# Feeding both activation parts of a fold product through one 512-column matmul

## The edit

In every fold except the last of layer 1, each product takes the high and the low activations in one matmul of 512 columns against the high weights, into both halves of the bank, and adds low weights x high activations to the second half. Before, these were two matmuls of 256 columns into the first half. The two halves are then added up by VectorE: the copies and quarters take 512 columns, the quarter is put over the copy, and each addition to hT becomes two. The first copy goes to rstd_row instead of tmp. The squares of tiles 1 to 5 are added to sqsum by accumulating transfers that GpSimd issues, instead of by GpSimd itself. The activation tiles lie where they lay; they are only named as one tile of both parts.

```diff
-        fold_hi = at("fold_hi", 56, [P, PLAIN_K, S], F32R)
+        fold_both = at("fold_both", 0, [P, 2, 28, S], F32R)
+        fb_both = at("fb_both", 88, [P, 2, 3, KT, S // 2], F32R)
...
-        copy_1, copy_u, copy_7 = tmp[:, 2, 0:S // 2], tmp[:, 2, S // 2:S], tmp[:, 3, 0:S // 2]
+        copy_1, copy_u, copy_7 = rstd_row[:, 0:S // 2], tmp[:, 2, 0:S // 2], tmp[:, 2, S // 2:S]
...
+        def fold_wide(layer, i):
+            return i < FOLDS - layer
+
+        def fold_sum_copy(layer, i, m):
+            if fold_wide(layer, i):
+                return {1: rstd_row[:, :], 6: tmp[:, 2, :], 7: tmp[:, 3, :]}[m]
+            return {1: copy_1, 6: copy_u, 7: copy_7}[m]
+
+        def fold_moving(m, k):
+            if m in (7, 5, 6):
+                return fb_both[:, :, (7, 5, 6).index(m), k, :]
+            return fold_both[:, :, k + (0 if m in (1, 4) else KT), half(1 if m in (3, 4) else 0)]
...
 # ScalarE
-                        act.wait_ge(fquarter_ready, fold_quarter_at(layer, i - 1, {1: 11, 6: 21, 7: 22}[m]))
+                        act.wait_ge(fold_added, folded(layer, i - 1) - (2 if m == 1 else 1))
...
-                    act.activation(dst, fold_part(layer, i, m), ACT.Copy).then_inc(fcopied, 1)
+                    src = fold_bank(layer, i, m)[:, :] if fold_wide(layer, i) else fold_part(layer, i, m)
+                    act.activation(fold_sum_copy(layer, i, m), src, ACT.Copy).then_inc(fcopied, 1)
...
-                        act.wait_ge(sq_added, (KT - 1) * (norm - 1) + j - 2)
+                        act.wait_ge(square_in, squares_in(layer, j - 2))
...
 # GpSimd
-                for i in range(2, FOLDS):
-                    third_sum(layer, i)
-                    add_squares(norm, 2 * i - 2, max(1, 2 * i - 4))
-                add_squares(norm, KT if layer == 0 else KT - 2, KT - 4)
+                third_sum(layer, 2)
+                square_sums(layer, 1, 2)
+                third_sum(layer, 3)
+                square_sums(layer, 2, 6)
...
+            def square_sums(layer, j0, j1):
+                for j in range(j0, j1):
+                    if j > 1:
+                        pool.wait_ge(square_in, squares_in(layer, j - 1))
+                    pool.wait_ge(sq_ready, 8 * (3 * layer + 2) + j + 1)
+                    pool.dma_start(sqsum[:, :], tmp[:, j % 2, :], accum_op=ALU.add).then_inc(square_in, 16)
...
 # VectorE
-                            dve.wait_ge(sq_added, (KT - 1) * (norm - 1) + 2 * i - 1)
...
-                    dve.tensor_tensor(tmp[:, c // 20, half(1 if c == 22 else 0)], fold_part(layer, i, m), copy, ALU.add)\
+                    src = fold_bank(layer, i, m)[:, :] if fold_wide(layer, i) else fold_part(layer, i, m)
+                    both = fold_sum_copy(layer, i, of)
+                    dve.tensor_tensor(both, src, both, ALU.add)\
                         .then_inc(fquarter_ready, 1)
 
+                def fold_add_wide(i, c):
+                    j = 2 * i + (c == 20)
+                    e = {11: half(0), 20: slice(0, S), 12: half(1)}[c]
+                    out, op = hT[:, j, e], ALU.subtract if c == 20 else ALU.add
+                    if c == 11:
+                        dve.wait_ge(fquarter_ready, fold_quarter_at(layer, i, 11))
+                        parts = [rstd_row[:, half(h)] for h in range(2)]
+                    elif c == 20:
+                        dve.wait_ge(fquarter_ready, fold_quarter_at(layer, i, 21))
+                        out = out.rearrange("p (a t) -> p a t", a=2)
+                        parts = [tmp[:, 2:4, half(h)] for h in range(2)]
+                    else:
+                        dve.wait_ge(fold_done, fold_at(layer, i, 3))
+                        parts = [fold_part(layer, i, 3, h) for h in range(2)]
+                    k = step(dve.tensor_tensor(out, out, parts[0], op))
+                    dve.wait_ge(dve_step, k)
+                    dve.tensor_tensor(out, out, parts[1], op).then_inc(fold_added, 1)
...
 # TensorE
-                        pe.matmul(out, hi[:, w], x_h, start=(k == 0 and (m in (1, 2, 7) or m == 3 and alone)), stop=False,
-                                  skip_group_check=True)
-                        pe.matmul(out, hi[:, w], x_l, start=False, stop=False, skip_group_check=True)
+                        first = k == 0 and (m in (1, 2, 7) or m == 3 and alone)
+                        if fold_wide(layer, i):
+                            pe.matmul(fold_bank(layer, i, m)[:, :], hi[:, w], fold_moving(m, k), start=first, stop=False,
+                                      skip_group_check=True)
+                            out = fold_part(layer, i, m, 1)
+                        else:
+                            pe.matmul(out, hi[:, w], x_h, start=first, stop=False, skip_group_check=True)
+                            pe.matmul(out, hi[:, w], x_l, start=False, stop=False, skip_group_check=True)
                         ins = pe.matmul(out, lo[:, w], x_h, start=False, stop=(k == KT - 1), skip_group_check=True)
```

More of the change, by code:

```diff
@@ L200, in program @@
         act_hi = at("act_hi", 44, [P, FT - PLAIN_K, S], F32R)
-        fold_hi = at("fold_hi", 56, [P, PLAIN_K, S], F32R)
+        fold_both = at("fold_both", 0, [P, 2, 28, S], F32R)
+        fb_both = at("fb_both", 88, [P, 2, 3, KT, S // 2], F32R)
         fb_f = at("fb_f", 88, [P, 3, KT, S // 2])
-        fb_lo = at("fb_lo", 88, [P, 3, KT, S // 2], F32R)
-        fb_hi = at("fb_hi", 112, [P, 3, KT, S // 2], F32R)
         t_lo = at("t_lo", 32, [P, 3, UW], F32R)
@@ L385, in program @@
         mid_ready = sem("mid_ready")
+        square_in = sem("square_in")
         fshi_ready = sem("fshi_ready")
@@ L609, in fold_bank, with fold_part, squares_in @@
             return auxs[e] if (i + layer) % 2 else accs[(F_ACC[layer] + A_DN + e) % 4]
-        def fold_part(layer, i, m):
-            return fold_bank(layer, i, m)[:, 0:S // 2]
+        def fold_part(layer, i, m, e=0):
+            return fold_bank(layer, i, m)[:, half(e)]
+        def fold_wide(layer, i):
[8 more added lines that the diff above has]
+            return fold_both[:, :, k + (0 if m in (1, 4) else KT), half(1 if m in (3, 4) else 0)]
+        def squares_in(layer, j):
+            return 16 * (5 * layer + j)
         def fold_half(m):
@@ L626, in fold_high @@
             if m in (7, 5, 6):
-                return fb_hi[:, (7, 5, 6).index(m), :, :]
+                return fb_both[:, 1, (7, 5, 6).index(m), :, :]
             k, c = fold_half(m)
-            return fold_hi[:, k, c]
+            return fold_both[:, 1, k, c]
         def fold_low(m):
             if m in (7, 5, 6):
-                return fb_lo[:, (7, 5, 6).index(m), :, :]
+                return fb_both[:, 0, (7, 5, 6).index(m), :, :]
             k, c = fold_half(m)
-            return act_lo[:, k, c]
+            return fold_both[:, 0, k, c]
         used, mid = [], [0]
@@ L1038, in fold_copy @@
                     if i:
-                        act.wait_ge(fquarter_ready, fold_quarter_at(layer, i - 1, {1: 11, 6: 21, 7: 22}[m]))
+                        act.wait_ge(fold_added, folded(layer, i - 1) - (2 if m == 1 else 1))
                     else:
                         act.wait_ge(quarter_ready, quarters_at(layer, PAIRS - 1))
-                    dst = {1: copy_1, 6: copy_u, 7: copy_7}[m]
-                    act.activation(dst, fold_part(layer, i, m), ACT.Copy).then_inc(fcopied, 1)
+                    src = fold_bank(layer, i, m)[:, :] if fold_wide(layer, i) else fold_part(layer, i, m)
+                    act.activation(fold_sum_copy(layer, i, m), src, ACT.Copy).then_inc(fcopied, 1)
                 def down_square(j):
@@ L1172, in last_square @@
                 act.wait_ge(fold_added, folded(LAYERS - 1, FOLDS - 2) + added)
-                act.wait_ge(sq_added, (KT - 1) * 5 + KT - 3)
+                act.wait_ge(square_in, squares_in(1, 5))
                 act.activation(tmp[:, j % 2, half(e)], hT[:, j, half(e)], ACT.Square).then_inc(sq_ready, 1)
@@ L1364, in down_sums @@
                 third_sum(layer, 1)
-                for i in range(2, FOLDS):
-                    third_sum(layer, i)
-                    add_squares(norm, 2 * i - 2, max(1, 2 * i - 4))
-                add_squares(norm, KT if layer == 0 else KT - 2, KT - 4)
+                third_sum(layer, 2)
+                square_sums(layer, 1, 2)
+                third_sum(layer, 3)
+                square_sums(layer, 2, 6)
+                if layer == 0:
+                    for j in (KT - 2, KT - 1):
+                        pool.wait_ge(sq_ready, 8 * (norm - 1) + j + 1)
+                        if j == KT - 2:
+                            pool.wait_ge(square_in, squares_in(0, 5))
+                        else:
+                            pool.wait_ge(sq_added, (KT - 1) * norm - 1)
+                        pool.tensor_tensor(sqsum[:, :], sqsum[:, :], tmp[:, j % 2, :], ALU.add)\
+                            .then_inc(sq_added, KT - 2 if j == KT - 2 else 1)
+            def square_sums(layer, j0, j1):
```

(17 more changed lines are left out.)

## The computation

```python
def swiglu(h, w_gate_up, w_down):
    gu = h @ w_gate_up
    g, u = gu[..., :D_FF], gu[..., D_FF:]
    return (jax.nn.silu(g) * u) @ w_down

for layer in range(DEPTH):
    ...
    h = h + swiglu(rmsnorm(h, ffn_norm[layer]), ffn_w_gate_up[layer], ffn_w_down[layer])
return rmsnorm(h, final_norm)
```

## Where the time went without the edit

| | |
|---|---|
| time, median of 3 runs | 1374.82 us (1374.54 to 1374.98) |
| profiled execution: its own time, its span | 1374.26 us, 1372.5 us |
| granted TensorE clock, mean over the span | 0.998 |
| TensorE (PE) busy | 1362.6 us, 99% |
| VectorE (DVE) busy | 1017.8 us, 74% |
| ScalarE (ACT) busy | 700.8 us, 51% |
| GpSimd (POOL) busy | 186.2 us, 14% |
| chain that ended last: share of PE | 96% |

### One profiled run, no edit

How to read it: one execution, slowest core, us unless ns; L and a number is a source line. 1 busy time by engine, 2 the same in 40 slices (tenths; PEclk the granted TensorE clock), 3 DMA queues, 4 the chain that set the end, 5 groups by cost and what they waited for, 6 DMA issues and landing times.

```text
span 1372.5 us, 21272 instructions
## 1 busy us (share of the span) xinstructions
PE 1362.6 (99%) x8048; PEld 1199.7 (87%) x8048; DVE 1017.8 (74%) x1453; ACT 700.8 (51%) x1056; POOL 186.2 (14%) x185
## 2 busy tenths in 40 slices
PE   9999999999999999999999999999999999999997
PEld 8988888889999988998887888988888999998997
DVE  6656556469788999985578855755558978899985
ACT  6633534355455556453756635534445455557342
POOL 0013200110122200021211211100020122210021
PEclk9999999999999999999999999999999999999999
DMA  9721321223676754444221212542022477764442
GB/s 355 261 92 63 106 90 36 92 77 108 170 184 176 197 149 138 138 154 154 96 88 47 77 47 77 182 156 77 32 100 69 150 174 189 188 177 142 118 140 78
DMA packets 54461, 176.56 MB, mean 129 GB/s; under 512 B 6624, under 2 KB 7136, under 8 KB 54240
## 3 DMA queue, kind: packets, MB, share of 16 engines
q1 hardware_dynamic: 38592, 136.79, 29.1%
q0 software_dynamic: 12032, 28.32, 10.4%
q10 hardware_dynamic: 3744, 10.17, 2.0%
HBM read 173.16 MB, written 2.10 MB: 128 GB/s over the span
## 4 chain that ended last, share of the span: by engine, by line
PE 96%; DVE 2%; ACT 1%; issue 1%; DMA 0%; POOLq 0%; POOL 0%; ACTq 0%; DVEq 0%
PE acc L2434 15%; PE acc L2436 15%; PE acc L2435 15%; PE acc L2759 8%; PE acc L2764 8%; PE acc L2762 4%; PE acc L2763 4%; PE acc L2482 3%; PE acc L2483 3%; PE acc L2484 3%; PE aux L2816 2%; PE aux L2815 2%; PE aux L2813 2%; PE aux L2759 2%; PE acc L2816 2%; PE acc L2815 2%
## 5 line engine op out<-in xcount | busy, mean ns | idle before, releaser
L1465 DVE TENSOR_TENSOR w_lo<-raw,w_hi 128x1024 fp32r<-128x1024 f32 (+1 forms) x149 | 181.3, 1218 | 97.1 <-ACT w_hi L743 96.6
L743 ACT ACTIVATE w_hi<-raw 128x1024 fp32r<-128x1024 f32 (+1 forms) x149 | 152.9, 1028 | 81.2 <-PE acc L2436 42.3
L2434 PE MATMUL acc<-u_hi,w_hi 128*128 128x512 f32 x352 | 138.7, 394 | 0.0
L2436 PE MATMUL acc<-u_hi,w_lo 128*128 128x512 f32 x352 | 137.2, 390 | 0.0
L2435 PE MATMUL acc<-u_lo,w_hi 128*128 128x512 f32 x352 | 137.1, 389 | 0.0
L2764 PE MATMUL acc<-b_both,w_lo 128*128 128x256 f32 x432 | 122.0, 282 | 0.0
L2764 PE MATMUL acc<-b_both,s_lo 128*128 128x256 f32 x432 | 121.6, 282 | 0.0
L2759 PE MATMUL acc<-b_both,s_hi 128*128 128x512 f32 x336 | 121.3, 399 | 0.0
L1341 POOL TENSOR_TENSOR sqsum<-sqsum,tmp 128x512 f32<-128x512 f32 x40 | 58.3, 1458 | 368.3 <-ACT tmp L752 322.8
L2434 PE MATMUL acc<-y_hi,w_hi 128*128 128x512 f32 x256 | 100.1, 391 | 0.0
L2436 PE MATMUL acc<-y_hi,w_lo 128*128 128x512 f32 x256 | 99.7, 389 | 0.0
(11 more groups left out here) (358 smaller groups left out, 3885.5 us busy)
## 6 DMA issues: line engine op xcount, KB each, us to landing
raw<-in_weights SPq DMA_DIRECT2D x253, 512.0 KB, 3.3
memT<-in_weights POOLq DMA_DIRECT2D x56, 256.0 KB, 4.8
raw<-in_weights POOLq DMA_DIRECT2D x28, 256.0 KB, 3.7
raw<-in_weights POOLq DMA_DIRECT2D x8, 512.0 KB, 5.3
hT<-in_x_t ACTq DMA_DIRECT2D x4, 512.0 KB, 7.2
x_tok<-in_x ACTq DMA_DIRECT2D x4, 512.0 KB, 5.3
memT<-in_weights POOLq DMA_DIRECT2D x4, 512.0 KB, 5.9
raw<-in_weights SPq DMA_DIRECT2D x5, 256.0 KB, 5.9
```

The lines of the kernel that those rows point to most:

```text
L743: act.activation(w_hi[:, s, c], raw[:, s, c], ACT.Copy).then_inc(hi_ready, 1)
L1465: dve.tensor_tensor(w_lo[:, s, c], raw[:, s, c], w_hi[:, s, c].bitcast(F32), ALU.subtract)\
L2434: pe.matmul(out, w_h, x_h, start=first, stop=False)
L2436: return pe.matmul(out, w_l, x_h, start=False, stop=last)
```

## A guess before measuring

TensorE, busy 99% of the span, was taken to bound the kernel. Delays of 2 x 2.0 us from VectorE's added work, less 1.0 and 0.6 us regained, gave +2.4 us: 1377.2 us, range 1374.0 to 1379.5.

## Timing with the edit

Run time stayed within half a per cent, up by 0.29%.

The changed kernel takes 1378.70 us (median of 8 runs, 1376.43 to 1379.89) against 1374.55 us; the ratio is 1.0029, 95% interval 1.0020 to 1.0039. The profiled execution took 1376.43 us (span 1374.7 us), the shortest of the eight, so the first trace shows 2.2 us of the 4.1; a second trace, of 1379.17 us, follows under the experiments.

The account below looks back on a forecast made before the run.

Parts of the forecast that it names:

- The gain on TensorE: Folds: one 512- and one 256-column matmul replace three per group, saving about 0.0067 us in each of 392 groups, 2.6 us.
- The price on VectorE: Wide folds: summing two bank halves widens three quarters and makes three hT additions two dependent ones each, 2.4 us per fold.
- How much reaches TensorE: Second fold, third product: its low part comes 2.4 us later, leaving TensorE some 2.0 us behind, in each layer.
- The sum, +2.4 us: Whole kernel: 2 x 2.0 us late, less 1.0 and 0.6 us given back, giving 1377.2 us; chance of slower 0.40.
- what TensorE makes up behind them: Remaining groups after the delay: 152 in layer 0 give back 1.0 us, 96 in layer 1 give back 0.6 us.
- The other side: VectorE finds unseen slack, TensorE never stalls and the whole 2.6 us are kept, 1372.2 us; chance of faster 0.17.
- What the transfers do: Five square sums per layer leave GpSimd for transfers, which were said to have room; no cost was put in the sum.

## Looking back

### Why it became slower, and what of the forecast held

The main cause is VectorE's added work in the first fold of each layer, where VectorE has no idle time and produces what TensorE takes next. With all matmuls of the change in place but VectorE adding only half of each bank in those two folds, the kernel took 1374.58 us in place of 1378.70 and 1378.24 us (two measurements of the change): 3.7 to 4.1 us, as much as the whole net loss. In the trace it is four waits of TensorE, 1.0 to 1.2 us each, 4.4 us together. VectorE's added work in the other folds costs about 1.8 us more, and the gain on TensorE, some 1.9 us, about pays for that.

**The gain on TensorE.** It was forecast at 0.0067 us for each of 392 groups of matmuls, 2.6 us, from the starts in another stage that already used the form. It is there: with VectorE relieved in the same way in all seven wide folds the kernel took 1372.75 us, 1.9 us under the kernel before, with about 1 us of waits left in its trace; there the folds of layer 0 were 1.25 us shorter, 0.0056 us for each of their 224 groups. In the changed kernel a product of eight groups took 2.83 us where it had taken 2.88, and behind a wait in some stretches 2.77 us. The Trainium skill, TensorE: Matmul & The Clock Gate, section "Wait — 56ns, not 53.3ns?", has about 2.5 ns as the fixed cost of a matmul once the array is warm. By that figure, as an estimate, one matmul less per group would save 1.0 us in all; the traces differ, with 6 to 14 ns per group (2.88 less 2.83 or 2.77 us, over eight), and they decide.

**The price on VectorE.** It was forecast at 2.4 us per fold, from the durations of 256- and 512-column additions. Against the changed kernel with all folds narrow, the seven wide folds add 16.4 us of VectorE's busy time (1025.9 and 1009.5 us), 2.34 us each.

**How much reaches TensorE.** It was forecast that TensorE would be 2.0 us late at the third product of the second fold, in each layer. In the first trace that product starts 27.88 us after the first fold did in layer 0 and 27.87 us in layer 1, against 25.92 us before: 1.95 us late. This step was right almost to the number: VectorE began the weight sum's low part 2.38 us later, and TensorE starts that product on it.

**The sum, +2.4 us, was too small: it left out waits and undersized what TensorE makes up behind them.** Measured are +4.1 and, in the second measurement, +3.6 us. The sum followed VectorE's added work no further than the second fold, and so left out the waits behind it. VectorE's longer additions also delay the square sums after layer 0 (a wait of 0.6 us; that stretch grew by 0.8 us) and the start of the last fold's transposes (0.5 to 0.6 us; that fold grew by 0.4 to 0.5 us), 1.3 us that the forecast put at nothing. With VectorE relieved in the later folds too, 1374.58 became 1372.75 us, and both stretches were no longer than before. The other way, TensorE made up more than was forecast: behind the waits it ran at 2.77 us a product in three of the four layers traced. So the folds of layer 0 ended only 0.04 and 0.2 us late where 1.0 was forecast, and the first three of layer 1 0.8 and 1.4 us where 1.4 was. From the first fold on, the two traces therefore show +2.2 and +2.9 us, near the forecast's +2.4 partly by luck.

What lifts the median above these traces is shown only in part. The executions of the changed kernel, 1376.4 to 1379.9 us, differ in the traces by the choice between 2.77 and 2.83 us per product (0.64 us in three folds) and by the first 31 us, where one of them lost 2.0 us at a granted clock of 0.93. A mean clock of 0.997 or less was on record in 9 of 17 executions of the changed kernel and 9 of 43 of the kernel before; those 9 of the changed kernel were 1.3 us longer than its other 8. What decides the rate or the clock is open.

**The other side.** The strongest way to a faster kernel was that VectorE had slack that the trace did not show. In the first folds it has none (29.84 us busy of 30): its relief from waits for the square sums was worth nothing, and with all folds narrow but the rest of the change kept the time was 1374.20 us, that of before.

**What the transfers do.** Moving the additions of squares from GpSimd to transfers had been forecast as harmless. It is more than that: with GpSimd adding the squares and everything else as changed, the kernel took 1382.75 us, 4.3 us more (medians of 1382.75 and 1378.5 us), and VectorE's 1024-column addition beside GpSimd's took 2.32 us in place of 1.22. The Trainium skill, SBUF — State Buffer, section "Who interferes with whom", says that a VectorE instruction with two inputs in SBUF contends with a GpSimd instruction that reads SBUF; the trace agrees. Not all of the 4.3 us is shown to be this: TensorE's waits for the square sums and for the last fold's transposes grew by 1.4 and 1.1 us, but 1.7 us more lie in the waits for quarters in the first folds, and in layer 0 that wait comes before GpSimd's first addition.

**Late weights.** The waits for the quarter in the first folds also move with something that happens just ahead of the folds: how long VectorE waits for a weight whose transfer lands late. At 0.4 to 0.7 us of that, TensorE waited 1.0 to 1.2 us for the quarter in the changed kernel; with GpSimd adding the squares it was 1.4 and 1.3 us, and TensorE waited 1.9 and 1.8 us. Also the waits for quarters that are left where VectorE is relieved follow such a delay (0.7 us behind 1.24 us). Why the transfer lands late is open.

**Not explained.** With only the first fold of each layer narrow the kernel took 1376.43 us, not the 1373.3 that was expected, and 1.85 us more than with wide matmuls and VectorE relieved in those folds; some 0.7 us of that is the gain of the wide groups (an estimate from 2.88 and 2.83 us per product). Its trace shows 1.7 us of waits against an expected gain of 1.9 us, 0.6 us of them behind a late weight, but it is the trace of the shortest execution, 1.6 us under the median.

### What to carry to other kernels

Before moving work from the bottleneck engine to another, look at that engine's idle time in the very stretch, not at its share of the span: VectorE was busy 74% overall and 99% (29.84 of 30 us) where it mattered. Follow the added microseconds to the next item that the bottleneck engine takes, compare with the lead that it has there (0.2 and 0.5 us here), and do the same at the ends of the stage, where a chain of small additions comes last. The cheapest test is to leave the new work out on the receiving engine in one stretch alone and keep everything else.

### What the chip showed beyond that

- The same sequence of wide groups ran at two rates, 2.77 and 2.83 us for a product of 16 matmuls, at a granted clock of 1.00 in both. Each change to the faster rate came where TensorE had just waited, but not every wait brought one. The way back to 2.83 us came once behind a wait (layer 1 of the changed kernel's second trace) and once, with VectorE relieved in all wide folds, in the middle of a product at about 1306.2 us, without any.
- A transfer that adds 256 KB from one SBUF tile to another landed in 3.8 us (median), and no VectorE addition of 1024 columns beside it took longer than 1.23 us; GpSimd's own addition of the same data made the one that started during it 1.1 us longer.
- Two additions of which the second needs the first start 0.45 us apart at 256 columns (553.44 and 553.89 us in the changed kernel), while the next independent instruction follows after 0.35 us (554.24 us); making one addition into two dependent ones adds the 0.45 us.
